# Encoder block on eight cores: in the channel mixer's steps the down unit is split ahead of the gated row, and a modulation row is summed at the step's end

## The chip, the cores and the metric

The kernel runs on the eight cores of one Trainium2 chip. Cores 0 to 3 lie on one die, cores 4 to 7 on the other. There is no exchange between cores: each computes the 256 of 2048 positions that are its own. The metric is the device time of the slowest core in microseconds (us).

## The reference

One layer on `x` (1, 2048, 1024) in float32, with a modulation vector from `c`. All weights come from HBM.

```
mod = silu(c) @ w_ada + b_ada ; sh1, sc1, gt1, sh2, sc2, gt2 = split(mod, 6)
h = rms_norm(x) * (1 + sc1) + sh1
... state-space head and pooling head on h @ w_in, joined, @ w_out -> mixed
x = x + gt1 * mixed
h = rms_norm(x) * (1 + sc2) + sh2
v, g = split(h @ w_up, 2)                      # 1024 -> 2 x 2816
g = causal_dwconv(g, w_conv, b_conv)           # width 3, per channel
x = x + gt2 * ((silu(g) * v) @ w_down)         # 2816 -> 1024
return rms_norm(x, g_norm_final)
```

The change lies in the last part, the channel mixer.

## The kernel before

**Layout.** Features lie on the 128 partitions, a core's 256 positions (and two before them) along the free axis. The 2816 hidden features are 22 tiles of 128 (NF = 22), and the channel mixer runs over them in 22 *steps* j = 0 to 21. A step needs three weight *units* of 128 x 1024 float32 (512 KB): the gate unit g(j), the value unit v(j) and the down unit d(j).

**Split weights.** A float32 product is made of three fp32r products. Each unit goes through a ring of four buffers: SyncE loads `w_raw` (`load_unit`), ScalarE casts it to `w_h` (`unit_high`, the row at L529), VectorE subtracts to get the rest `w_l` (`unit_low`, L1030). A cast waits until TensorE has finished with the unit that had the slot four units before; a load waits for the low half of the unit four before. The units come in the order g0, v0, g1, v1, d0, g2, v2, d1, g3, v3, d2 and so on, d21 last; the same split is made of the activations (`h_h`, `h_l`, `hid_h`, `hid_l`).

**A step.** TensorE makes the gate product of tile j (`up`, 24 matmuls at L1351 to L1353), the value product (24), and then the down product of tile j - 1 (`down`, 24 at L1754), which adds into four PSUM banks over all steps. From the gate product ScalarE makes small "ties" (L739, L741) and VectorE norms it (`gate_n`, L1311) and convolves it (L1313 to L1315); ScalarE applies silu (L748) and copies the value's tie (L750); VectorE norms the value (`value_n`, L1322) and multiplies (`hid_f`, the gated row, L1326); ScalarE casts it (`hid_h`, L754), and VectorE subtracts (`hid_l`, L1328). The down product of the step waits for `hid_l` and for the low half of d(j).

**The order by hand.** Each engine runs one list of instructions in the order of the code; semaphores join the lists. Where the units' casts and subtractions stand in a step is set by `ring_units(j)`, in three places: `before` (v(j+1), behind the ties on ScalarE and behind the convolution on VectorE), `behind` (d(j)) and `last` (g(j+2)), both at the step's end.

**The modulation row.** In steps 3 to 10 VectorE also sums one raw tile of `w_ada` against silu(c) (`mod_tile`, L1212, 128 x 1024) for the gate gt2. SyncE loads these tiles (`load_mac`) into two buffers, in its one queue just ahead of a value unit, and a third load waits until the first tile is used.

**The start of the mixer.** `first_gate` begins the gate product of step 0 while the last block of x is still normed: the sum of squares of block 7 (`norm_sum`, L1693) stands among these matmuls. VectorE makes the norm row from it (L881 to L891), without which no convolution starts.

Of the kernel before, what the change touches and what calls it, by code (L numbers as in the profile page):

```python
# [28 lines left out]
KD = D // P  # L29
# [17 lines left out]
NF = D_FF // P  # L47
# [36 lines left out]
def unit_g(j):  # L84
    return U_FF + (0 if j == 0 else 3 * j - 1)


def unit_v(j):
    return unit_g(j) + 1


def unit_d(j):
    return U_FF + (3 * j + 4 if j < NF - 1 else 3 * NF - 1)


def ring_units(j):

    before = [unit_v(j + 1)] if 0 < j < NF - 1 else []
    behind = [unit_d(j)] if j < NF - 1 else []
    last = [unit_g(j + 2)] if j < NF - 2 else [unit_d(NF - 1)] if j == NF - 2 else []  # L100
    return before, behind, last


# [19 lines left out]
def build(nc, I):  # L123
# [40 lines left out]
    def col(name, i=0, n=1):  # L164
        a = COLS[name][0] + i
        return cols[:, a:a + n]
# [115 lines left out]
    def lo_of(u):  # L282

        return ring_lo, u + 1

    def used(u):

        if u < U_GLU:
            return p_mm, u + 1
        if u < U_OUT:  # L290
            return g_mm, 2 * (u - U_GLU) + 2
        if u < U_FF:
            return out_mm, u - U_OUT + 1
        j = next(j for j in range(NF) if u in (unit_g(j), unit_v(j), unit_d(j)))
        return {unit_g(j): up_g, unit_v(j): up_v, unit_d(j): down_mm}[u], j + 1
# [20 lines left out]
    def mac_slot(n):  # L316
        return MAC_SLOT[n] if n < 3 * KD else n % 2
# [4 lines left out]
    def mac_landed(n):  # L322

        i = mac_sem(n)
        return ld_mac[i], 16 * sum(mac_sem(k) == i for k in range(n + 1))
# [142 lines left out]
    def _(act):  # L468
# [56 lines left out]
        def unit_high(u):  # L525
            act.wait_ge(ld_raw[u % NR], 16 * (u // NR + 1))
            if u >= NH:
                act.wait_ge(*used(u - NH))
            A.copy(wh[u % NH][:], raw[u % NR][:]).then_inc(ring_hi, 1)  # L529
# [205 lines left out]
        for j in range(NF):  # L735
            before, behind, last = ring_units(j)
            t, g, v = ties[j % 2], ps[j % 2], ps[2 + j % 2]
            act.wait_ge(up_g, j + 1)
            A.activation(t[:, 0:1], g[:, MT:MT + 1], ACT.Identity, scale=conv_sum[:, j:j + 1], bias=col("conv", 3 * NF + j))  # L739
            for i in range(HALO):  # L740
                last_tie = A.mul(t[:, 2 + i:3 + i], g[:, MT:MT + 1], halo_off[:, i:i + 1])  # L741
            last_tie.then_inc(tie_r, 1)
            for u in before:
                unit_high(u)
            act.wait_ge(conv_r, j + 1)
            if j >= 2:
                act.wait_ge(hid_f, j - 1)
            A.activation(sg[j % 2][:], cv[j % 2][:], ACT.Silu).then_inc(silu_r, 1)  # L748
            act.wait_ge(up_v, j + 1)
            A.copy(t[:, 1:2], v[:, OWN:OWN + 1]).then_inc(tie_r, 1)  # L750
            act.wait_ge(hid_f, j + 1)
            if j >= 2:
                act.wait_ge(down_mm, j - 1)
            A.copy(ah[j % 2][:], hf[j % 2][:]).then_inc(hid_hi, 1)  # L754
            for u in behind + last:
                unit_high(u)
        load_table(ACT.Sqrt, 2)
        for k in range(KD):
# [92 lines left out]
    def _(dve):  # L851
# [174 lines left out]
        def unit_low(u):  # L1026
            dve.wait_ge(ring_hi, u + 1)
            if u >= NH:
                dve.wait_ge(*used(u - NH))
            TT(wl[u % NH][:], raw[u % NR][:], wh[u % NH][:].bitcast(F32), ALU.subtract).then_inc(ring_lo, 1)  # L1030
# [118 lines left out]
        def pool_edge():  # L1149
# [3 lines left out]
        behind = {1: [(x_low, 11)], 3: [(x_low, 12)], 4: [(early_map, 0)], 5: [(window_start, 8, 12)],  # L1153
                  6: [(window_end, 8, 12, 4), (u_out, 8), (x_low, 13), (early_map, 1)],
                  7: [(u_out, 9), (early_map, 2)], 8: [(u_out, 10), (early_map, 3)], 9: [(x_low, 14), (u_out, 11)], 11: [(window_start, 12, 14)],
                  12: [(window_end, 12, 14, 5), (x_low, 15), (u_out, 12)], 13: [(u_out, 13)]}
# [18 lines left out]
        for r in range(8):  # L1175
            dve.wait_ge(ld_its[r // 4], 32)
            dve.wait_ge(st_mm, r + 1)
            for g in range(4 * r, 4 * r + 4):
                src = ps[r % 4][:, g % 4 * P:(g % 4 + 1) * P]
                STT(us[:, 0, g, :], src, 1.0, it[:, g].rearrange("p t h -> p (t h)"), ALU.mult, ALU.mult, accum_out=red[:, 0, g:g + 1])  # L1180
                last = STT(its[:, g], src, 1.0, its[:, g], ALU.mult, ALU.mult, accum_out=red[:, 1, g:g + 1])
# [24 lines left out]
        def mod_tile(n):  # L1206

            if n == 3 * KD:
                dve.wait_ge(c_ready, 1)
            dve.wait_ge(*mac_landed(n))  # L1210
            t, c = mraw[mac_slot(n)][:], MODS[n // KD] * KD + n % KD
            STT(t, t, 1.0, csl2[:], ALU.mult, ALU.mult, accum_out=modc[:, c:c + 1]).then_inc(mac_used, 1)  # L1212

        def mod_out(i):

            if i == 3:
                dve.wait_ge(mac_used, KD)
            else:
                dve.wait_ge(part_out, i + 2)
            src = modc[:, MODS[i] * KD:(MODS[i] + 1) * KD]  # L1220
            if i == 1:
                STT(a2[:], src, 1.0, col("g_ffn", 0, KD), ALU.add, ALU.mult).then_inc(a2_ready, 1)
            elif i == 3:
                L(TT(gt2[:], src, col("b_ada", MODS[i] * KD, KD), ALU.add))
# [77 lines left out]
        for j in range(NF):  # L1302
            c, g, v = cv[j % 2][:], ps[j % 2], ps[2 + j % 2]
            a, t = ga[j % 2], ties[j % 2]
            before, behind, last = ring_units(j)

            dve.wait_ge(up_g, j + 1)
            if j >= 2:
                dve.wait_ge(silu_r, j - 1)
            dve.wait_ge(tie_r, 2 * j + 1)  # L1310
            L(TT(a[:], g[:, 0:MT], norm, ALU.mult))  # L1311
            L(TT(a[:, 0:HALO], a[:, 0:HALO], t[:, 2:2 + HALO], ALU.add))
            L(TS(c, a[:, 0:OWN], col("conv", j), t[:, 0:1], ALU.mult, ALU.add))  # L1313
            L(STT(c, a[:, 1:1 + OWN], col("conv", NF + j), c, ALU.mult, ALU.add))
            STT(c, a[:, 2:2 + OWN], col("conv", 2 * NF + j), c, ALU.mult, ALU.add).then_inc(conv_r, 1)  # L1315
            for u in before:
                unit_low(u)
            if 3 <= j < 3 + KD:
                mod_tile(3 * KD + j - 3)
            dve.wait_ge(up_v, j + 1)  # L1320
            dve.wait_ge(tie_r, 2 * j + 2)
            L(TT(va[j % 2][:], v[:, 0:OWN], norm[:, HALO:], ALU.mult))  # L1322
            dve.wait_ge(silu_r, j + 1)
            if j >= 2:
                dve.wait_ge(hid_lo, j - 1)
            STT(hf[j % 2][:], va[j % 2][:], t[:, 1:2], sg[j % 2][:], ALU.add, ALU.mult).then_inc(hid_f, 1)  # L1326
            dve.wait_ge(hid_hi, j + 1)
            TT(al[j % 2][:], hf[j % 2][:], ah[j % 2][:].bitcast(F32), ALU.subtract).then_inc(hid_lo, 1)  # L1328
            for u in behind + last:
                unit_low(u)  # L1330
        mod_out(3)

        for k in range(KD):
# [14 lines left out]
    def _(pe):  # L1348
        def three(out, sh, sl, mh, ml, first, last):

            T.matmul(out, sh, mh, start=first, stop=False)  # L1351
            T.matmul(out, sh, ml, start=False, stop=False)  # L1352
            return T.matmul(out, sl, mh, start=False, stop=last)  # L1353
# [194 lines left out]
        for r in range(8):  # L1548
            if r >= 4:
                pe.wait_ge(st_red, r - 3)  # L1550
            for g in range(4 * r, 4 * r + 4):
                for h in range(HALVES):
                    last = T.matmul(ps[r % 4][:, g % 4 * P:(g % 4 + 1) * P], ee[:, h, g, :], us[:, h, g, :], start=h == 0, stop=h == 1)  # L1553
            last.then_inc(st_mm, 1)

        for r in range(NG8):
            if r >= 2:
                pe.wait_ge(ut_ev, r - 1)
            for g in range(8 * r, 8 * r + 8):
                last = T.transpose(ps[6 + r % 2][:, g % 8 * 64:(g % 8 + 1) * 64], us[FLIP0:P, 1, g, :], ident[FLIP0:P, FLIP0:P])  # L1560
# [3 lines left out]
        for r in range(8):  # L1564
            if r >= 2:
                pe.wait_ge(isb_ev, r - 1)
            for g in range(4 * r, 4 * r + 4):
                last = T.transpose(ps[4 + r % 2][:, g % 4 * P:(g % 4 + 1) * P], it[:, g].rearrange("p t h -> p (t h)"), ident[:])
# [83 lines left out]
        for b in range(KS):  # L1652
            pe.wait_ge(y_act, 2 * b + 2)
            for t in range(CH):
                last = T.transpose(ps[YT_BANK[b]][:, t * NC:(t + 1) * NC], yh[:, t, b * P:(b + 1) * P], ident[0:NC, 0:NC])
# [12 lines left out]
        for t in range(KS):  # L1668
            u = U_GLU + t
# [3 lines left out]
            for part in range(2):  # L1673
                for k in range(KS):
                    c = slice(k * 2 * P + part * P, k * 2 * P + (part + 1) * P)
                    y = [a[:, k].rearrange("p c t -> p (c t)")[:, CH - HALO:] for a in (yth, ytl)]
                    last = three(ps[GLU_BANK[t % 2] + part][:, 0:MT], wh[u % NH][:, c], wl[u % NH][:, c], *y, k == 0, k == KS - 1)
# [13 lines left out]
        def norm_sum(k):  # L1691
            pe.wait_ge(x1_sq, k + 1)
            T.matmul(ps[4][:, 0:MT], ones[:], sqb[k % 2][:], start=k == 0, stop=k == KD - 1, skip_group_check=True).then_inc(n_mm, 1)  # L1693
# [41 lines left out]
        def first_gate():  # L1735

            pe.wait_ge(*lo_of(unit_g(0)))
            pe.wait_ge(h_lo, KD)
            for k in range(KD - 1):
                up_part(0, 0, k)  # L1740
                if k == 2:
                    norm_sum(KD - 1)
            pe.wait_ge(h_lo, KD + 1)
            up_part(0, 0, KD - 1).then_inc(up_g, 1)
# [25 lines left out]
        for k in range(KD):  # L1770
            pe.wait_ge(x1_sq, KD + k + 1)
            for i in range(OWN // P):
                last = T.matmul(ps[1][:, i:i + 1], fsq[:, k, i * P:(i + 1) * P], ones[:, 0:1],
                                start=k == 0 and i == 0, stop=k == KD - 1, skip_group_check=True)
# [76 lines left out]
```

## Time and profile before

| What | Value |
|---|---|
| Median of 3 runs | 529.01 us (528.58 to 530.9) |
| The profiled execution | 532.14 us, of which the slowest core's span is 530.6 us |
| Spans of the eight cores | 521.6 to 530.6 us |
| TensorE busy (slowest core) | 478.6 us, 90% of the span |
| VectorE busy | 372.5 us, 70% |
| ScalarE busy | 233.4 us, 44% |
| DMA | 88.52 MB, mean 167 GB/s |

The profile is of one execution; its own time lies 3.13 us above the median. A share of busy time is a mean over stages: in the channel mixer, which takes the last 220 us, TensorE is busy nearly all the time. The profile also shows the clock that TensorE was granted, as a share of full speed; it differs between cores and between stretches.

### The profile page before, as it was taken

The page shows a single profiled execution, that of the slowest core. Times are in us where ns is not written, and L with a number is a line of the kernel's source. Part 1 is how long each engine was busy: PE and PEld are TensorE (multiplying, and loading weights), DVE is VectorE, ACT ScalarE, POOL GpSimd, SP SyncE. Part 2 cuts the span into 40 slices and gives each one's busy share as a digit, 9 for nine tenths or more (in the row PEclk, how much of TensorE's full clock was granted, in tenths as well). Part 3 has the DMA queues.
Part 4 walks back from the last instruction along what each step waited for, and adds up shares of the span by engine and source line. Part 5 has one row for each costly group of instructions (what it writes and reads, how often), then busy time and mean ns, then how long its engine had stood idle before and what let it go on. Part 6 is the DMA issues. An engine that isn't in the chain of part 4 may idle for free.

```text
span 530.6 us, 10581 instructions; the slowest of 8 cores (521.6 to 530.6 us)
## 1 busy us (share of the span) xinstructions
PE 478.6 (90%) x3510; PEld 414.6 (78%) x3510; DVE 372.5 (70%) x782; ACT 233.4 (44%) x453; POOL 42.7 (8%) x80
## 2 busy tenths in 40 slices
PE   3599979869997897898979997999999999999993
PEld 0266647659866795487767997999999999999993
DVE  4887347798599798356164577778878777777763
ACT  1362284811553505136244555445344454545353
POOL 2000000000000195435000000000000000000000
PEclk9989999979899999798879999888888989898985
DMA  7997432310420556369996233675765556454402
GB/s 216 335 309 259 133 104 60 116 42 22 115 63 2 133 148 201 103 165 325 337 338 230 98 112 119 223 254 166 271 200 202 181 174 202 166 183 146 142 1 81
DMA packets 28870, 88.52 MB, mean 167 GB/s; under 512 B 6864, under 2 KB 8016, under 8 KB 28304
## 3 DMA queue, kind: packets, MB, share of 16 engines
q1 hardware_dynamic: 26160, 86.72, 51.0%
q10 hardware_dynamic: 2656, 1.12, 0.8%
q8 instruction: 29, 0.48, 0.4%
q14 instruction: 25, 0.20, 0.2%
HBM read 83.50 MB, written 1.05 MB: 159 GB/s over the span
## 4 chain that ended last, share of the span: by engine, by line
PE 71%; DVE 11%; issue 6%; DMA 5%; ACT 4%; SPq 1%; DVEq 1%; ACTq 0%
PE bank L1754 13%; PE bank L1351 11%; PE bank L1353 10%; PE bank L1352 10%; PE bank L1457 4%; PE bank L1458 4%; DMA w_raw<-units 3%; PE bank L1464 3%; PE bank L1553 3%; PE bank L1404 1%; PE bank L1361 1%; PE bank L1582 1%; PE bank L1586 1%; ACT w_h L529 1%; PE bank L1516 1%
## 5 line engine op out<-in xcount | busy, mean ns | idle before, releaser
L1030 DVE TENSOR_TENSOR w_l<-w_raw,w_h 128x1024 fp32r<-128x1024 f32 x82 | 98.9, 1226 | 33.1 <-ACT w_h L529 33.0
L1351 PE MATMUL bank<-h_h,w_h 128*128 128x260 f32 (+1 forms) x352 | 104.7, 297 | 0.3 <-DVE h_l L1278 0.3
L1353 PE MATMUL bank<-h_h,w_l 128*128 128x260 f32 (+1 forms) x352 | 104.5, 297 | 0.0
L1352 PE MATMUL bank<-h_l,w_h 128*128 128x260 f32 (+1 forms) x352 | 104.3, 296 | 0.0
L529 ACT CAST w_h<-w_raw 128x1024 fp32r<-128x1024 f32 x82 | 83.6, 1046 | 27.1 <-PE bank L1353 16.2
L1351 PEld LDWEIGHTS bank<-h_h,w_h 128*128 128x128 f32 x352 | 73.5, 209 | 0.7 <-issue 0.6
L1352 PEld LDWEIGHTS bank<-h_l,w_h 128*128 128x128 f32 x352 | 73.5, 209 | 0.0
L1353 PEld LDWEIGHTS bank<-h_h,w_l 128*128 128x128 f32 x352 | 73.5, 209 | 0.0
L1754 PE MATMUL bank<-hid_h,w_h 128*128 128x256 f32 x176 | 52.8, 300 | 2.9 <-DVE w_l L1030 2.9
L1457 PE MATMUL bank<-wu_h,x_h 128*128 128x512 f32 x120 | 52.6, 438 | 0.2
L1754 PE MATMUL bank<-hid_l,w_h 128*128 128x256 f32 x176 | 52.6, 299 | 0.0
L1754 PE MATMUL bank<-hid_h,w_l 128*128 128x256 f32 x176 | 52.5, 298 | 0.0
L1458 PE MATMUL bank<-wu_l,x_h 128*128 128x512 f32 x120 | 47.9, 399 | 0.0
L1754 PEld LDWEIGHTS bank<-hid_h,w_h 128*128 128x128 f32 x176 | 37.4, 212 | 3.2 <-issue 3.0
L1754 PEld LDWEIGHTS bank<-hid_h,w_l 128*128 128x128 f32 x176 | 37.4, 213 | 0.0
L1754 PEld LDWEIGHTS bank<-hid_l,w_h 128*128 128x128 f32 x176 | 37.4, 213 | 0.0
L748 ACT ACTIVATE silu<-conv 128x256 f32<-128x256 f32 x22 | 9.2, 418 | 51.3 <-DVE conv L1315 51.3
L1464 PE MATMUL bank<-wu_h,x_l 128*128 128x512 f32 x120 | 31.7, 400 | 0.0
L1457 PEld LDWEIGHTS bank<-wu_h,x_h 128*128 128x128 f32 x120 | 23.1, 192 | 9.4 <-issue 6.2
L754 ACT CAST hid_h<-hid_f 128x256 fp32r<-128x256 f32 x22 | 8.9, 407 | 47.2 <-DVE hid_f L1326 47.2
L1464 PEld LDWEIGHTS bank<-wu_h,x_l 128*128 128x128 f32 x120 | 22.3, 191 | 5.2 <-issue 0.8
L939 DVE TENSOR_TENSOR x_l<-x_raw,x_h 128x1024 fp32r<-128x1024 f32 x16 | 19.6, 1222 | 9.0 <-ACT x_h L473 8.3
(324 smaller groups left out, 935.3 us busy)
## 6 DMA issues: line engine op xcount, KB each, us to landing
w_raw<-units SPq DMA_DIRECT2D x82, 512.0 KB, 4.3
mod_raw<-w_adr SPq DMA_DIRECT2D x24, 512.0 KB, 11.3
ada<-w_adr SPq DMA_DIRECT2D x16, 512.0 KB, 11.3
x_raw<-xu SPq DMA_DIRECT2D x16, 512.0 KB, 4.5
mod_raw<-w_ada SPq DMA_DIRECT2D x8, 512.0 KB, 4.8
x_own<-xo SPq DMA_DIRECT2D x2, 1120.0 KB, 12.5
wu_raw<-wu SPq DMA_DIRECT2D x4, 512.0 KB, 17.1
it_swapped<-it SPq DMA_DIRECT2D x4, 512.0 KB, 7.2
```

The costliest lines, as they stand in the source:

```text
L529: A.copy(wh[u % NH][:], raw[u % NR][:]).then_inc(ring_hi, 1)
L748: A.activation(sg[j % 2][:], cv[j % 2][:], ACT.Silu).then_inc(silu_r, 1)
L939: TT(xl[n % 2][:], xraw[n % 2][:], xh[n % 2][:].bitcast(F32), ALU.subtract).then_inc(x_lo, 1)
L1030: TT(wl[u % NH][:], raw[u % NR][:], wh[u % NH][:].bitcast(F32), ALU.subtract).then_inc(ring_lo, 1)
L1351: T.matmul(out, sh, mh, start=first, stop=False)
L1352: T.matmul(out, sh, ml, start=False, stop=False)
L1353: return T.matmul(out, sl, mh, start=False, stop=last)
L1457: T.matmul(o, xh[n % 2][:, k], wuh[:, k], start=k == 0, stop=False)
L1458: T.matmul(o, xh[n % 2][:, k], wul[:, k], start=False, stop=False)
L1464: last = T.matmul(o, xl[n % 2][:, k], wuh[:, k], start=False, stop=k == KD - 1)
L1553: last = T.matmul(ps[r % 4][:, g % 4 * P:(g % 4 + 1) * P], ee[:, h, g, :], us[:, h, g, :], start=h == 0, stop=h == 1)
L1754: last = T.matmul(o, s[u % NH][:, ks], m[j % 2][:], start=j == 0 and k % 2 == 0 and n == 0, stop=j == NF - 1 and n == 2, skip_group_check= ...
```

## The change

On ScalarE and VectorE the down unit's split moves ahead. ScalarE casts d(j) right behind the copy of the value's tie, ahead of the cast of the gated row; VectorE subtracts d(j)'s low half right behind the gated row `hid_f`, ahead of `hid_l`. The modulation row moves from ahead of `value_n` to the end of the step. The last down unit, d(21), moves from the end of step 20 to step 21, behind that step's convolution. And the sum of squares of block 7 stands behind the first of the eight blocks of the first gate product instead of behind the third. Nothing is added or removed.

```
 def ring_units(j):
-    before = [unit_v(j + 1)] if 0 < j < NF - 1 else []
+    before = [unit_v(j + 1)] if 0 < j < NF - 1 else [unit_d(NF - 1)] if j == NF - 1 else []
     behind = [unit_d(j)] if j < NF - 1 else []
-    last = [unit_g(j + 2)] if j < NF - 2 else [unit_d(NF - 1)] if j == NF - 2 else []
+    last = [unit_g(j + 2)] if j < NF - 2 else []
...
             A.copy(t[:, 1:2], v[:, OWN:OWN + 1]).then_inc(tie_r, 1)
+            for u in behind:
+                unit_high(u)
             act.wait_ge(hid_f, j + 1)
...
-            for u in behind + last:
+            for u in last:
                 unit_high(u)
...
-            if 3 <= j < 3 + KD:
-                mod_tile(3 * KD + j - 3)
             dve.wait_ge(up_v, j + 1)
...
             STT(hf[j % 2][:], va[j % 2][:], t[:, 1:2], sg[j % 2][:], ALU.add, ALU.mult).then_inc(hid_f, 1)
+            for u in behind:
+                unit_low(u)
             dve.wait_ge(hid_hi, j + 1)
             TT(al[j % 2][:], hf[j % 2][:], ah[j % 2][:].bitcast(F32), ALU.subtract).then_inc(hid_lo, 1)
-            for u in behind + last:
+            for u in last:
                 unit_low(u)
+            if 3 <= j < 3 + KD:
+                mod_tile(3 * KD + j - 3)
...
                 up_part(0, 0, k)
-                if k == 2:
+                if k == 0:
                     norm_sum(KD - 1)
```

Behind the edits the line numbers are two (VectorE) or four (TensorE) higher.

VectorE in step 3, the first with a modulation row, from the low half of v(4) (`w_l_184`) to the next step's first row. Before: d(3) is `w_l_185`, g(5) is `w_l_186`.

```order
L1030 TENSOR_TENSOR w_l_184<-w_raw_176,w_h_180 128x1024
L1212 SCALAR_TENSOR_TENSOR mod_raw_188,mod<-mod_raw_188,c_silu_202 128x1024
L1322 TENSOR_TENSOR value_n_233<-bank,row_211 128x256
L1326 SCALAR_TENSOR_TENSOR hid_f_225<-value_n_233,ties_235,silu_223 128x256
L1328 TENSOR_TENSOR hid_l_229<-hid_f_225,hid_h_227 128x256
L1030 TENSOR_TENSOR w_l_185<-w_raw_177,w_h_181 128x1024
L1030 TENSOR_TENSOR w_l_186<-w_raw_178,w_h_182 128x1024
L1311 TENSOR_TENSOR gate_n_230<-bank,row_211 128x258
```

And of the change, the same place:

```order
L1032 TENSOR_TENSOR w_l_184<-w_raw_176,w_h_180 128x1024
L1322 TENSOR_TENSOR value_n_233<-bank,row_211 128x256
L1326 SCALAR_TENSOR_TENSOR hid_f_225<-value_n_233,ties_235,silu_223 128x256
L1032 TENSOR_TENSOR w_l_185<-w_raw_177,w_h_181 128x1024
L1330 TENSOR_TENSOR hid_l_229<-hid_f_225,hid_h_227 128x256
L1032 TENSOR_TENSOR w_l_186<-w_raw_178,w_h_182 128x1024
L1214 SCALAR_TENSOR_TENSOR mod_raw_188,mod<-mod_raw_188,c_silu_202 128x1024
L1313 TENSOR_TENSOR gate_n_230<-bank,row_211 128x258
```

The low half of d(3) now stands between the gated row and `hid_l`, and the modulation row behind the low half of g(5).

ScalarE in the same step, from silu to the next step's ties. Before:

```order
L748 ACTIVATE silu_223<-conv_221 128x256
L750 COPY ties_235<-bank 128x1
L754 CAST hid_h_227<-hid_f_225 128x256
L529 CAST w_h_181<-w_raw_177 128x1024
L529 CAST w_h_182<-w_raw_178 128x1024
L739 ACTIVATE ties_234<-bank,cols,conv_sum 128x1
```

And of the change, the same rows:

```order
L748 ACTIVATE silu_223<-conv_221 128x256
L750 COPY ties_235<-bank 128x1
L529 CAST w_h_181<-w_raw_177 128x1024
L756 CAST hid_h_227<-hid_f_225 128x256
L529 CAST w_h_182<-w_raw_178 128x1024
L739 ACTIVATE ties_234<-bank,cols,conv_sum 128x1
```

The cast of d(3) (`w_h_181`) has passed the cast of the gated row; that of g(5) stays behind it.

VectorE at the last step, where d(21) is `w_l_185`. Before, from the end of step 20 to the last `hid_l`:

```order
L1328 TENSOR_TENSOR hid_l_228<-hid_f_224,hid_h_226 128x256
L1030 TENSOR_TENSOR w_l_184<-w_raw_176,w_h_180 128x1024
L1030 TENSOR_TENSOR w_l_185<-w_raw_177,w_h_181 128x1024
L1311 TENSOR_TENSOR gate_n_231<-bank,row_211 128x258
...
L1315 SCALAR_TENSOR_TENSOR conv_221<-gate_n_231,cols,conv_221 128x256
L1322 TENSOR_TENSOR value_n_233<-bank,row_211 128x256
L1326 SCALAR_TENSOR_TENSOR hid_f_225<-value_n_233,ties_235,silu_223 128x256
L1328 TENSOR_TENSOR hid_l_229<-hid_f_225,hid_h_227 128x256
```

And of the change:

```order
L1032 TENSOR_TENSOR w_l_184<-w_raw_176,w_h_180 128x1024
L1330 TENSOR_TENSOR hid_l_228<-hid_f_224,hid_h_226 128x256
L1313 TENSOR_TENSOR gate_n_231<-bank,row_211 128x258
...
L1317 SCALAR_TENSOR_TENSOR conv_221<-gate_n_231,cols,conv_221 128x256
L1032 TENSOR_TENSOR w_l_185<-w_raw_177,w_h_181 128x1024
L1322 TENSOR_TENSOR value_n_233<-bank,row_211 128x256
L1326 SCALAR_TENSOR_TENSOR hid_f_225<-value_n_233,ties_235,silu_223 128x256
L1330 TENSOR_TENSOR hid_l_229<-hid_f_225,hid_h_227 128x256
```

The low half of d(21) has moved from ahead of the last convolution to behind it, ahead of the last `value_n`.

## Rows read from the trace of the kernel before

**Rows 1.** All cores: time from first to last instruction, mean granted TensorE clock.

```profile
core 3: 530.6 us, clock 0.897
...
core 5: 523.0 us, clock 0.953
```

**Rows 2.** Stretches, core 3: length, busy us of PE, PEld, DVE, ACT, POOL, clock, DMA, GB/s.

```profile
331.00:418.00 87.00, 87.00 (x659) 86.95 (x657) 69.45 (x117) 39.11 (x85) 0.00 (x0) 0.82 0.62 212
418.00:517.00 99.00, 99.00 (x769) 98.88 (x769) 72.78 (x125) 46.93 (x99) 0.00 (x0) 0.87 0.45 150
```

**Rows 3.** The same view of core 5.

```profile
331.00:418.00 87.00, 80.95 (x657) 79.45 (x657) 69.28 (x116) 38.71 (x83) 0.00 (x0) 0.99 0.61 209
```

**Rows 4.** Chain that ended last, core 3: start, length, work that set the end.

```profile
319.67 0.50 DVE hid_f L1326
320.56 1.05 ACT w_h L529
321.77 1.24 DVE w_l L1030
...
341.57 3.20 PE bank L1754 x24
351.17 3.20 PE bank L1754 x24
...
418.07 2.98 PE bank L1754 x24
...
510.83 6.42 PE bank L1754 x48
```

**Rows 5.** Timeline of TensorE, core 3: start, duration, line, tiles [idle before <- releaser].

```profile
313.05 0.28 PE L1351 MATMUL bank<-h_h,w_h 128*128 128x258 f32 x1
...
313.41 0.28 PE L1351 MATMUL bank<-h_h,w_h 128*128 128x258 f32 x1
...
323.25 0.36 PE L1754 MATMUL bank<-hid_h,w_h 128*128 128x256 f32 x1 [2.86 <-DVE w_l L1030]
```

**Rows 6.** Timeline of VectorE, core 3: the norm row's start and the last step.

```profile
310.10 0.43 DVE L881 TENSOR_SCALAR row<-bank 128x258 f32<-128x258 f32 x1 [0.55 <-PE bank L1693]
...
511.59 0.42 DVE L1322 TENSOR_TENSOR value_n<-bank,row 128x256 f32<-128x256 f32 x1 [0.72 <-ACT ties L750]
...
513.40 0.42 DVE L1328 TENSOR_TENSOR hid_l<-hid_f,hid_h 128x256 fp32r<-128x256 f32 x1 [0.65 <-ACT hid_h L754]
```

**Rows 7.** Timeline of VectorE, core 5: steps with and without a modulation row.

```profile
351.52 0.43 DVE L1328 TENSOR_TENSOR hid_l<-hid_f,hid_h 128x256 fp32r<-128x256 f32 x1 [0.65 <-ACT hid_h L754]
352.54 2.36 DVE L1030 TENSOR_TENSOR w_l<-w_raw,w_h 128x1024 fp32r<-128x1024 f32 x2 [0.59 <-ACT w_h L529]
...
358.25 1.22 DVE L1212 SCALAR_TENSOR_TENSOR mod_raw<-mod_raw,c_silu 128x1024 f32<-128x1024 f32 x1
...
361.19 0.43 DVE L1328 TENSOR_TENSOR hid_l<-hid_f,hid_h 128x256 fp32r<-128x256 f32 x1 [0.65 <-ACT hid_h L754]
...
426.64 0.43 DVE L1328 TENSOR_TENSOR hid_l<-hid_f,hid_h 128x256 fp32r<-128x256 f32 x1 [0.65 <-ACT hid_h L754]
...
435.18 0.43 DVE L1328 TENSOR_TENSOR hid_l<-hid_f,hid_h 128x256 fp32r<-128x256 f32 x1 [0.65 <-ACT hid_h L754]
```

**Rows 8.** Waits of TensorE, core 5, from 280 us: total, times, longest.

```profile
PE bank L1754 <- DVE w_l L1030: 8.8, 8, 2.9
PE bank L1754 <- DVE hid_l L1328: 3.0, 1, 3.0
```

**Rows 9.** Waits of ScalarE, core 3, from 309 to 517 us.

```profile
ACT hid_h L754 <- DVE hid_f L1326: 47.2, 22, 2.9
```

**Rows 10.** Timeline of SyncE's queue, core 3.

```profile
350.47 0.38 SPq L372 DMA_DIRECT2D mod_raw<-w_ada  x1
351.18 8.86 SPq L360 DMA_DIRECT2D w_raw<-units  x3
```

**Rows 11.** DMA issues of the page: count, size, median us to landing.

```profile
w_raw<-units SPq DMA_DIRECT2D x82, 512.0 KB, 4.3
```

## The prediction

> **What bounds the kernel now.** I read the spans and granted clocks of all cores first, then the stretches of the channel mixer on one core of each die, then the chain that ended last, then the two engines beside TensorE on that chain, and last the waits. The core that sets the time is core 3: 530.6 us at a mean clock of 0.897, where core 5 on the other die needs 523.0 us at 0.953 [rows 1]. From 331 to 517 us core 3 has TensorE busy for 186.00 of 186 us, at a clock of 0.82 and then 0.87 [rows 2]; core 5, at 0.99, is busy for only 80.95 of the first 87 us [rows 3]. So two limits lie almost on top of each other here, and the reader should see both.
>
> On core 3 the limit is TensorE at its granted clock. The chain that ended last passes from one down product to the next: 9.60 us from 341.57 to 351.17 us and 169.26 us for the 18 steps from 341.57 to 510.83 us, 9.40 each [rows 4]. At full clock three matmuls of a step start every 0.36 us [rows 5]; a step has 24 such threes, so it would take 8.64 us.
>
> On core 5 the limit is VectorE. Its hid_l rows stand 9.67 us apart (351.52 to 361.19 us) while a step holds a raw modulation row, and 8.54 us apart (426.64 to 435.18 us) afterwards [rows 7]. In each of these loops VectorE waits 0.65 us for ScalarE's hid_h and then 0.59 us for ScalarE's next cast, 1.24 us in which it does nothing [rows 7]. TensorE of core 5 waits 8.8 us in all for low halves and 3.0 us for the last hid_l [rows 8]. On core 3 the same VectorE loop is hidden, since 9.60 us of throttled matmuls hardly undercut 9.67 us.
>
> Every step has one more cost, at its start: TensorE stands idle for 2.86 us before the first down product at 323.25 us, released by a low half on VectorE [rows 5].
>
> **The change part by part.** *Down unit ahead of the gated row.* ScalarE now casts unit d of step j right behind the value tie, before hid_h, and VectorE subtracts its low half between hid_f and hid_l. No instruction is added: per step one cast of 1.05 us and one subtraction of 1.24 us move [rows 4]. The cast needs its raw unit and the end of the value product, no more, so it fills time in which ScalarE waits for hid_f, 47.2 us over 22 steps or 2.1 us each [rows 9]; without that cover it would put 1.05 us in front of hid_h. VectorE's subtraction fills the wait for hid_h, and hid_h and the cast of the next gate unit run under it, so both waits go: 9.67 - 1.24 = 8.43 us with a modulation row, 8.54 - 1.24 = 7.30 us without. Both lie below 8.64 us. On cores like 5 TensorE becomes the bound at any clock; on core 3, where TensorE never waited after the first down product, this alone gives nothing but the start.
>
> *The start.* The chain there is hid_f at 319.67, the cast at 320.56, the subtraction from 321.77, and the down product at 323.25 us [rows 4, 5]. Two pieces shorten it. The sum of squares of the last block is issued two blocks earlier, six matmuls or 0.72 us by the 0.36 us for three; VectorE waited 0.55 us for it before the first norm row [rows 5, 6], and it has a low half to do until then, so I take 0.5 us. Then the cast is done before hid_f ends. From hid_f, now at 319.17 us, the order is 0.50 us for itself, 1.24 us for the subtraction, 0.42 us for hid_l, some 0.1 us between them, and 0.25 us from VectorE to TensorE: about 321.5 us instead of 323.25, a gain of **1.75 us**. The bounds are 0.5 us (the cast is not ready, so nothing but the sum moves) and 2.86 us, the whole wait.
>
> *The modulation row at the step's end.* The same 1.2 us row of VectorE work (the step from 358.25 us) moves behind the last low half [rows 7]. Nothing on TensorE asks for it. But SyncE loads the next raw row only when a row is used, and the next value unit stands behind it in the same queue: 350.47 us for the row, 351.18 us for the unit [rows 10]. Both will now go out about 1.2 + 0.7 = 1.9 us after the gate unit's subtraction instead of at once. A unit lands 4.3 us after its issue [rows 11], so it is there 6.2 us after that subtraction, and ScalarE wants it one step later, 8.64 us at the earliest. Cost nothing, with 2.4 us of cover; past that, each us would be a us of a step, eight times.
>
> *The last down unit.* It leaves the end of step 20 and stands between the convolution and the value row of step 21. There VectorE waited 0.72 us for ScalarE before value_n at 511.59 us, and hid_l at 513.40 us came just in time for the last down product [rows 6]. The subtraction takes the wait's place and is longer: 1.24 minus 0.72, and with the overlap of neighbouring instructions (they start 1.14 us apart where the row is 1.22) between 0.3 and 0.5 us. I take **0.35 us lost**; the bounds are 0 and 1.24 us.
>
> *The eight steps with a modulation row.* From 341.57 to 418.07 us they take 76.50 us on core 3, 9.56 each [rows 4], and the VectorE loop of 9.67 us would not have let them run much faster. With that loop shorter, the clock decides what is gained. The bounds are 9.60 us (the clock these steps were granted), which gives -0.3 us, and 8.64 us (full), which gives 7.4 us. The nearest row is that of the ten steps behind them on the same core, where the loop was not in the way: 418.07 to 510.83 us, 9.28 each [rows 4]. With it the eight steps take 74.2 us, a gain of **2.3 us**. For it speaks also that the timed runs are faster than the profiled one, which a better clock would explain, and in such runs the 9.67 us would be the limit.
>
> Sum: 1.75 - 0.35 + 2.3 = 3.7 us. The profiled execution took 532.14 us, 3.13 us over the median of 529.01; taken from the median, 525.3 us.
>
> **A rule that speaks against it.** Core 3 held 0.82 while it was dense [rows 2], a clock between the two levels of 1.2 and 2.4 GHz. The Trainium skill, "TensorE: Matmul & The Clock Gate", section "Seeing it yourself", tells of a current limiter that takes a die to 13/16 of the clock under dense matmuls on several cores and holds it there. By it, cores that lose their waits would not run faster, die 1, which ran 0.99 here [rows 3], would join die 0, and the sum would be that of rival (b), 531.1 us instead of 525.3. The trace agrees on the ratio on core 3 and not on its lasting, since that core rose to 0.87 later while TensorE was never idle.
>
> **The rivals.** (a) *The clock of the slowest core holds in the eight steps.* They stay at 9.60 us, and only the ends move: 1.75 - 0.35 - 0.3 = 1.1 us, 527.9 us. For it: core 3 was busy throughout, so no wait of VectorE can have slowed it. Against it: the timed runs were faster, and what the clock does there is not the kernel's order alone.
>
> (b) *Slower: the clock falls for good.* Once no wait interrupts the stream, the slowest core gets 9.60 us in all 18 steps, 172.8 instead of 169.3 us, 3.5 us lost; with the ends, 2.1 us slower, 531.1 us. If the first steps, at clock 1.00 now, fall too, 2 x 0.96 more: 533.0 us. It decides as soon as the mean step passes 9.40 + 1.4/18 = 9.48 us.
>
> (c) *The clock is freed.* All 18 steps at 8.64 us: 169.3 - 155.5 = 13.8 us, with the ends 15.2 us, 513.8 us. Core 5 shows such steps without modulation rows. Between this and the forecast everything is possible; six tenths of the 13.8 us give 519.3 us.
>
> (d) *The change doesn't shorten the loop*, because unit d's raw data or its cast, or a value unit behind a modulation row, is late and VectorE waits there instead. Then 528.5 us (the earlier sum alone), or 531.7 us and more where such a late unit costs 0.4 us in each of eight steps (3.2 us). ScalarE's 2.1 us per step and the cover of 2.4 us speak against it.
>
> **How the numbers follow.** A measurement of this kernel tells about 0.5% (2.6 us) from no change. The forecast, 525.3 us, gets 0.36 (its own range 523.5 to 526.4); (a) 0.32; (c), anything under 523.5, 0.15; (b) 0.11, two thirds of it under 531.7; (d) 0.06. Faster is the forecast and (c), 0.51. Slower is the third of (b) that passes 531.7 and half of (d), 0.07. The same is (a), the rest of (b) and the rest of (d), 0.42. The range runs from the six tenths of (c), 519.3 us, to just above (b), 531.3 us; outside lie some 0.08 below and 0.09 above.
>
> **What would show it.** The hid_l rows of a fast core 8.6 us apart in modulation steps instead of 9.67, and the two VectorE waits for ScalarE gone; TensorE's wait before the first down product 1.0 to 1.3 us; no wait for low halves on any core; a wait below 1 us before the last down product; the step of the slowest core near 9.3 us. I am wrong if the clock of the slowest core moves, either way, by more than the waits are worth, or if TensorE waits for a value unit that came late behind a modulation row.

## The result, and the profile after

The change takes 514.09 us (median of 4 runs, 513.45 to 531.96), the kernel before beside it 529.45 us (4 runs, 528.58 to 530.9). The ratio is 0.9703, with a 95% interval of 0.967 to 0.9736: some 15 us faster, below the range that was given. One of the four runs (531.96 us) had one die at a clock of 0.87 to 0.92; it and such runs of the experiments are left out of every ratio.

Cores of the change, span and mean granted clock. The profiled execution took 513.45 us.

```profile
core 3: 510.9 us, clock 0.958
...
core 5: 511.9 us, clock 0.956
```

Core 3, at 0.897 in the profile of before [rows 1], is now like core 5, and so are the others (0.954 to 0.968). A stretch of the channel mixer on core 5 (length, busy us of the engines, clock, DMA share, GB/s):

```profile
331.00:418.00 87.00, 87.00 (x730) 87.00 (x730) 76.63 (x131) 45.41 (x93) 0.00 (x0) 1.00 0.75 239
```

This answers to [rows 2, 3]. In the same 87 us TensorE now makes 730 matmuls where core 5 made 657 and core 3 659, and it does so at full clock and without a gap, on all eight cores. The chain that ended last, core 5 of the change (start, length, work):

```profile
327.63 2.88 PE bank L1758 x24
...
482.55 2.88 PE bank L1758 x24
```

From 327.63 to 482.55 us stand 18 steps, 8.61 us each; on core 3 of before they took 9.40 [rows 4]. VectorE of core 5 in one step with a modulation row (start, duration, tiles, idle time before and what ended it):

```profile
349.12 0.42 DVE L1330 TENSOR_TENSOR hid_l<-hid_f,hid_h 128x256 fp32r<-128x256 f32 x1
349.74 1.23 DVE L1032 TENSOR_TENSOR w_l<-w_raw,w_h 128x1024 fp32r<-128x1024 f32 x1 [0.20 <-ACT w_h L529]
350.88 1.22 DVE L1214 SCALAR_TENSOR_TENSOR mod_raw<-mod_raw,c_silu 128x1024 f32<-128x1024 f32 x1
...
356.52 1.22 DVE L1032 TENSOR_TENSOR w_l<-w_raw,w_h 128x1024 fp32r<-128x1024 f32 x1
357.66 0.42 DVE L1330 TENSOR_TENSOR hid_l<-hid_f,hid_h 128x256 fp32r<-128x256 f32 x1
```

The subtraction at 356.52 us lies where VectorE waited 0.65 us for `hid_h`; that wait is gone and the wait for the next cast is 0.20 instead of 0.59 us [rows 7]. The `hid_l` rows stand 8.54 us apart instead of 9.67, with the modulation row still in the step. What each engine waits for says which of the two is ahead (waits of core 5 of the change: total, times, longest), first TensorE from 280 us on, then VectorE from 309 us on:

```profile
PE bank L1758 <- DVE hid_l L1330: 1.6, 2, 0.9
```

```profile
DVE gate_n L1313 <- ACT ties L741: 11.8, 11, 2.5
DVE w_l L1032 <- ACT w_h L529: 4.0, 18, 0.6
```

TensorE has no wait for a low half left, 8.8 us in all before, and of the 1.6 us for `hid_l`, 0.93 stand before the last product, 3.0 before [rows 8]. In the eight steps with a modulation row VectorE's 8.54 us are its own pace, just under TensorE's 8.61; in most steps without a row it waits for the ties of the next gate product (11 waits, none from 335 to 410 us), so there TensorE sets the pace and VectorE is ahead.

**Where the 15 us lie.** Five rows of TensorE's timeline on core 5 of before: the first matmul of the first down product, of the third and of the eleventh (between these two lie the eight steps with a modulation row), and the first and the last one of the last product.

```profile
317.35 0.36 PE L1754 MATMUL bank<-hid_h,w_h 128*128 128x256 f32 x1 [2.86 <-DVE w_l L1030]
...
334.67 0.39 PE L1754 MATMUL bank<-hid_h,w_h 128*128 128x256 f32 x1
...
412.08 0.35 PE L1754 MATMUL bank<-hid_h,w_h 128*128 128x256 f32 x1 [0.85 <-DVE w_l L1030]
...
504.61 0.55 PE L1754 MATMUL bank<-hid_h,w_h 128*128 128x256 f32 x1 [3.02 <-DVE hid_l L1328]
...
509.66 0.41 PE L1754 MATMUL bank<-hid_h,w_l 128*128 128x256 f32 x1
```

And the same five on core 5 of the change:

```profile
318.79 0.36 PE L1758 MATMUL bank<-hid_h,w_h 128*128 128x256 f32 x1 [0.69 <-DVE hid_l L1330]
...
336.07 0.28 PE L1758 MATMUL bank<-hid_h,w_h 128*128 128x256 f32 x1
...
404.93 0.28 PE L1758 MATMUL bank<-hid_h,w_h 128*128 128x256 f32 x1
...
494.96 0.35 PE L1758 MATMUL bank<-hid_h,w_h 128*128 128x256 f32 x1 [0.93 <-DVE hid_l L1330]
...
497.77 0.28 PE L1758 MATMUL bank<-hid_h,w_l 128*128 128x256 f32 x1
```

The wait before the first down product fell from 2.86 us (the same on core 3 [rows 5]) to 0.69: 2.2 us. The eight steps took 412.08 - 334.67 = 77.4 us (9.68 each) and take 404.93 - 336.07 = 68.9 us: 8.6 us. From the first to the last down product it was 504.61 - 317.35 = 187.3 us and is 494.96 - 318.79 = 176.2 us: 11.1 us, of which 8.6 are these eight steps, 2.1 the wait before the last product (3.02 to 0.93) and 0.4 the other steps. From the first to the last matmul of the last product it was 509.66 - 504.61 = 5.05 us and is 2.81: 2.2 us on this core, 1.3 to 1.5 on the other three of its die.

That makes 15.5 us in the mixer of core 5. The medians differ by 15.4; they are of each run's slowest core, so that the two agree this well says little. The span of core 5 itself fell by 11.1 us only, from 523.0 to 511.9, because its first down product starts later here (318.79 us) although its wait is shorter: what lies ahead of the mixer took 3.6 us more. The cores scatter there: the first down product starts at 316.49 to 323.25 us before and at 310.58 to 318.79 in the change.

The wait before the last product goes with VectorE's lead. The `hid_l` ahead of the last starts 2.84 us before its product on core 5 of before (495.72 to 498.56) and 4.81 us in the change (486.18 to 490.99).

### The profile page after: what moved, and what is told of

It reads as the page before. It is cut to its first block, busy times and chain, and to the rows that moved or that the text cites. A ratio compares the mean times of both kernels' runs of the same rounds, so it can differ in the third digit from the quotient of the medians.

```text
span 511.9 us, 10581 instructions; the slowest of 8 cores (502.5 to 511.9 us)
## 1 busy us (share of the span) xinstructions
PE 461.8 (90%) x3510; PEld 396.4 (77%) x3510; DVE 371.1 (72%) x782; ACT 235.2 (46%) x453; POOL 42.4 (8%) x80
## 4 chain that ended last, share of the span: by engine, by line
PE 70%; DVE 13%; issue 6%; ACT 5%; DMA 4%; DVEq 1%; SPq 0%; ACTq 0%
PE bank L1758 12%; PE bank L1355 10%; PE bank L1357 10%; PE bank L1356 10%; PE bank L1461 4%; PE bank L1462 4%; DMA w_raw<-units 3%; PE bank L1468 3%; PE bank L1557 3%; PE bank L1365 2%; PE bank L1408 2%; PE bank L1586 1%; PE bank L1590 1%; ACT w_h L529 1%; PE bank L1520 1%
## 5 line engine op out<-in xcount | busy, mean ns | idle before, releaser
L1355 PE MATMUL bank<-h_h,w_h 128*128 128x260 f32 (+1 forms) x352 | 99.7, 283 | 0.3 <-DVE h_l L1280 0.3
L1357 PE MATMUL bank<-h_h,w_l 128*128 128x260 f32 (+1 forms) x352 | 99.5, 283 | 0.0
L1356 PE MATMUL bank<-h_l,w_h 128*128 128x260 f32 (+1 forms) x352 | 98.8, 281 | 0.0
L1355 PEld LDWEIGHTS bank<-h_h,w_h 128*128 128x128 f32 x352 | 66.3, 188 | 0.7 <-issue 0.6
L1356 PEld LDWEIGHTS bank<-h_l,w_h 128*128 128x128 f32 x352 | 66.3, 188 | 0.0
L1357 PEld LDWEIGHTS bank<-h_h,w_l 128*128 128x128 f32 x352 | 66.1, 188 | 0.0
L1758 PEld LDWEIGHTS bank<-hid_h,w_h 128*128 128x128 f32 x176 | 33.8, 192 | 2.0 <-issue 2.0
L1758 PEld LDWEIGHTS bank<-hid_h,w_l 128*128 128x128 f32 x176 | 33.7, 191 | 0.0
L1758 PEld LDWEIGHTS bank<-hid_l,w_h 128*128 128x128 f32 x176 | 33.7, 191 | 0.0
L1462 PEld LDWEIGHTS bank<-wu_l,x_h 128*128 128x128 f32 x120 | 23.1, 192 | 3.5 <-issue 0.2
```

What stands on the lines that cost most here:

```text
L1462: T.matmul(o, xh[n % 2][:, k], wul[:, k], start=False, stop=False)
L1758: last = T.matmul(o, s[u % NH][:, ks], m[j % 2][:], start=j == 0 and k % 2 == 0 and n == 0, stop=j == NF - 1 and n == 2, skip_group_check= ...
```

## The experiments

Two theories. **V**: VectorE's loop of 9.67 us set the pace of the eight modulation steps on all cores in the timed runs, and the change cut the loop. **C**: TensorE's granted clock set it, as core 3's profile suggests, and the change came with a better clock.

The kernel before took 529.88 us (median of 25 runs) beside the first four experiments told here and 528.95 us (11 runs) beside the other four.

**The start alone.** Before, with the new order in step 0 only, and the early sum of squares.

```
+            for u in behind if j == 0 else []:
+                unit_high(u)
             act.wait_ge(hid_f, j + 1)
...
+            for u in behind if j == 0 else []:
+                unit_low(u)
             dve.wait_ge(hid_hi, j + 1)
...
-            for u in behind + last:
+            for u in (behind if j else []) + last:
...
-                if k == 2:
+                if k == 0:
```

> Theory V (VectorE's loop of 9.67 and 8.54 us set the pace of the timed runs of before; the change cut the loop below TensorE's 8.6 us). Theory C (TensorE's granted clock set the pace; the shorter idle time ahead of the first down product, or fewer waits, kept the clock up). This kernel has the order of before in steps 1 to 21 and the order of the change in step 0 alone, with the early sum of squares. V: only the wait at the start shrinks, 1.75 us, and the loop gives even that back in part: 527 to 529 us, hid_l rows 9.67 and 8.54 us apart. C: with the short idle time the clock stays at 1.00 and the steps take 8.6 us: 514 to 517 us.

It took 526.37 us (525.5 to 527.46), ratio 0.9942 (0.9926 to 0.9958). TensorE, waits, then the first down product:

```profile
PE bank L1758 <- DVE w_l L1032: 6.7, 8, 0.9
PE bank L1758 <- DVE hid_l L1332: 3.6, 2, 2.9
```

```profile
318.57 0.36 PE L1758 MATMUL bank<-hid_h,w_h 128*128 128x256 f32 x1 [0.69 <-DVE hid_l L1332]
```

The start has its whole gain, 2.2 us of wait, and the waits of the later steps stay; `hid_l` rows stand 9.68 and 8.53 us apart on this core (2). The interval makes the start worth 2.2 to 3.9 of the 15 us.

**Down unit ahead, nothing else.** Before, with both halves of d(j) moved in every step; modulation row, last unit and sum of squares as before. The last two lines stand on both engines.

```
+            for u in behind:
+                unit_high(u)
             act.wait_ge(hid_f, j + 1)
...
+            for u in behind:
+                unit_low(u)
             dve.wait_ge(hid_hi, j + 1)
...
-            for u in behind + last:
+            for u in last:
```

> Only the down unit's cast and low half move ahead of the gated row, in all steps; the modulation row, the last down unit and the sum of squares stand as before. V: the two waits of VectorE, 1.24 us a step, are gone, the loop is 8.4 us with a modulation row, so nearly the whole gain is here: 514 to 517 us. C: the same time, if fewer waits keep the clock up; the rows tell (V: hid_l 8.4 to 8.6 us apart). If the modulation row's place matters, 518 to 522 us.

Its five runs took 514.04 to 528.04 us. The ratio, 0.9724 (0.9672 to 0.9775), rests on two of them, 514.04 and 514.6 us. VectorE of core 0, and TensorE's wait for it:

```profile
352.08 0.42 DVE L1332 TENSOR_TENSOR hid_l<-hid_f,hid_h 128x256 fp32r<-128x256 f32 x1
352.71 1.23 DVE L1032 TENSOR_TENSOR w_l<-w_raw,w_h 128x1024 fp32r<-128x1024 f32 x1 [0.20 <-ACT w_h L529]
...
360.63 0.42 DVE L1332 TENSOR_TENSOR hid_l<-hid_f,hid_h 128x256 fp32r<-128x256 f32 x1
```

```profile
PE bank L1758 <- DVE hid_l L1332: 2.0, 2, 1.4
```

The loop is 8.55 us and nearly the whole gain is there. The row's new place and the last unit's are not needed for it. The longer of the two waits, 1.41 us, is that before the first down product; the change has 0.69 there. So of the 2.2 us at the start the move of d(0) gave some 1.45 and the early sum of squares some 0.7.

**Modulation row at the end, nothing else.**

```
-            if 3 <= j < 3 + KD:
-                mod_tile(3 * KD + j - 3)
             dve.wait_ge(up_v, j + 1)
...
                 unit_low(u)
+            if 3 <= j < 3 + KD:
+                mod_tile(3 * KD + j - 3)
```

> Only the modulation row moves to the step's end. V: the row costs VectorE the same 1.2 us there and the two waits stay, so the loop stays 9.67 us: 528 to 530 us, no change. A rival that the row delayed the gated row and so the down product: 520 to 525 us.

It took 529.92 us, ratio 1.0002 (0.9978 to 1.0025), with a loop of 9.68 us. Its profiled execution has two cores on the same order, one at full and one at a low clock, whose first down products start within 0.5 us (321.24 and 320.78 us; cores 3 and 5 of before lie 5.9 us apart). Stretches of the two, core 0 first, and then their spans:

```profile
331.00:418.00 87.00, 81.98 (x676) 80.89 (x675) 68.99 (x117) 38.50 (x81) 0.00 (x0) 1.00 0.67 219
...
331.00:418.00 87.00, 87.00 (x654) 87.00 (x654) 68.89 (x116) 39.32 (x81) 0.00 (x0) 0.81 0.67 215
```

```profile
core 0: 527.4 us, clock 0.950
...
core 5: 526.3 us, clock 0.906
core 6: 525.4 us, clock 0.959
```

Core 5 at 0.81 shows TensorE 100% busy, core 0 at 1.00 shows 94%. Core 5 made 654 matmuls in the stretch and core 0 676, 3% more at a clock that was 23% higher, and the spans don't tell the two apart. In the steps with a row core 5's down products start 9.60 us apart without a wait, core 0's 9.67 with one: in this order the low clock mostly fills the waits for VectorE, and a full clock gains little.

**The gate unit's subtraction twice.** The change, with 128 x 1024 more of VectorE work in each of the steps that have a gate unit; `spare` is a new tile.

```
             for u in last:
+                dve.wait_ge(ring_hi, u + 1)
+                dve.wait_ge(*used(u - NH))
+                L(TT(spare[:], raw[u % NR][:], wh[u % NH][:].bitcast(F32), ALU.subtract))
                 unit_low(u)
```

> The change, with the gate unit's subtraction made twice in every step, the first time into a spare tile: 1.2 to 1.4 us of VectorE work put back where 1.24 us of waits went. V: the loop is 9.6 to 9.8 us again in the eight steps with a modulation row and about 8.6 us in the others, so 8 to 9 us come back less what VectorE is ahead: 519 to 525 us. C: TensorE waits for nothing new at the start, the clock stays at 1.00 and VectorE's idle time takes the work: 514 us.

It took 533.27 us (median), ratio to before 1.0071 (1.0037 to 1.0105). On core 6, the stretch, two rows of VectorE and TensorE's wait:

```profile
341.00:420.00 79.00, 70.34 (x575) 68.95 (x574) 69.74 (x110) 34.15 (x72) 0.00 (x0) 1.00 0.62 206
```

```profile
356.49 0.42 DVE L1331 TENSOR_TENSOR hid_l<-hid_f,hid_h 128x256 fp32r<-128x256 f32 x1
...
366.50 0.42 DVE L1331 TENSOR_TENSOR hid_l<-hid_f,hid_h 128x256 fp32r<-128x256 f32 x1
```

```profile
PE bank L1359 <- DVE w_l L1033: 10.5, 10, 1.5
```

Slower than was expected by V: the added row lengthened the loop by 1.47 us and not by 1.2 to 1.4, to 10.01 us with a modulation row and 8.87 without, so all 18 steps lie above 8.61 us and not eight alone. With a clock of 1.00 the gain is gone; C falls.

**A short modulation row.** Before, with only 8 of the row's 1024 elements summed.

```
-            STT(t, t, 1.0, csl2[:], ALU.mult, ALU.mult, ...)
+            STT(t[:, 0:8], t[:, 0:8], 1.0, csl2[:, 0:8], ALU.mult, ALU.mult, ...)
```

> The kernel before, with the modulation row summed over 8 of its 1024 elements (what is left out: the rest of the sum for the last gate), so that it costs VectorE 0.1 instead of 1.2 us in eight steps. All waits for ScalarE stay. V: the loop of those steps falls from 9.67 to 8.5 us, at TensorE's pace: 8 to 9 us gained, 520 to 522 us. C: VectorE's work doesn't matter, 529 to 530 us.

It took 518.52 us, ratio 0.9808 (0.9765 to 0.9851), some 10 us less, without any move.

```profile
352.73 0.42 DVE L1328 TENSOR_TENSOR hid_l<-hid_f,hid_h 128x256 fp32r<-128x256 f32 x1 [0.65 <-ACT hid_h L754]
...
359.46 0.16 DVE L1212 SCALAR_TENSOR_TENSOR mod_raw<-mod_raw,c_silu 128x8 f32<-128x8 f32 x1
361.34 0.43 DVE L1328 TENSOR_TENSOR hid_l<-hid_f,hid_h 128x256 fp32r<-128x256 f32 x1 [0.65 <-ACT hid_h L754]
```

```profile
PE bank L1754 <- DVE w_l L1030: 2.9, 1, 2.9
...
PE bank L1754 <- DVE hid_l L1328: 2.0, 1, 2.0
```

The loop is 8.61 us with both of the old waits in it, and the waits for low halves within the steps are gone; the start's 2.9 us stands. Taking 1.06 us of loop from each of eight steps is worth 8.5 us; this is V, shown on the order of before. The time is some 2 us below what was expected. On core 0, which is shown, the wait before the last product is 2.0 us instead of 3.0, and that product took 2.82 us at a clock of 1.00, where the four cores of die 1 took 4.10 to 5.05 us before.

**ScalarE's half alone.** Before, with only the cast of d(j) moved.

```
+            for u in behind:
+                unit_high(u)
             act.wait_ge(hid_f, j + 1)
...
-            for u in behind + last:
+            for u in last:
```

> Only ScalarE's half of the move: the down unit is cast ahead of the gated row, while VectorE subtracts both units behind hid_l as before. V: VectorE's wait of 0.59 us for the cast goes, the wait of 0.65 us for hid_h stays; the loop is 9.1 us with a modulation row and at TensorE's pace without: 8 x 0.6 us gained, 524 to 526 us. C: 529 to 530 us. A rival that the cast alone is what counts: 514 to 516 us.

It took 517.18 us, ratio 0.9777 (0.974 to 0.9815), far more gain than expected. VectorE of core 7, and the first matmuls of three of its down products, the first one's among them:

```profile
320.33 0.43 DVE L1330 TENSOR_TENSOR hid_l<-hid_f,hid_h 128x256 fp32r<-128x256 f32 x1 [0.60 <-ACT hid_h L756]
...
354.46 0.43 DVE L1330 TENSOR_TENSOR hid_l<-hid_f,hid_h 128x256 fp32r<-128x256 f32 x1 [0.65 <-ACT hid_h L756]
...
363.45 0.43 DVE L1330 TENSOR_TENSOR hid_l<-hid_f,hid_h 128x256 fp32r<-128x256 f32 x1 [0.65 <-ACT hid_h L756]
...
408.41 0.43 DVE L1330 TENSOR_TENSOR hid_l<-hid_f,hid_h 128x256 fp32r<-128x256 f32 x1 [0.65 <-ACT hid_h L756]
```

```profile
322.15 0.36 PE L1756 MATMUL bank<-hid_h,w_h 128*128 128x256 f32 x1 [2.17 <-DVE w_l L1032]
...
358.14 0.28 PE L1756 MATMUL bank<-hid_h,w_h 128*128 128x256 f32 x1
...
410.26 0.35 PE L1756 MATMUL bank<-hid_h,w_h 128*128 128x256 f32 x1 [0.18 <-issue]
```

One wait went and the loop is 9.00 us, 0.39 above TensorE's step, as was reckoned. But the expectation made every such step cost that. Where the product waits for its low half, as the first one does, it starts 1.82 us behind the start of `hid_l` (320.33 to 322.15 us). At 354.46 us the distance is 3.68 us, so VectorE is 1.86 us ahead; at 408.41 us it is 1.85 us, and the lead is used up. VectorE had built it in the steps without a row and spent it in the eight with one, and TensorE lost some 0.5 us over these eight: 69.3 us, 340.92 to 410.26, for eight steps of 8.61. What counts is the loop's excess over the eight steps, less the lead; the other steps, with a loop of 7.85 us, then refill it. The ends gain too: on core 7 the wait before the first down product is 2.17 us and that before the last 0.60.

**VectorE's half alone.** Before, with only the subtraction moved, so that it still waits for a cast that stands behind `hid_h`.

```
+            for u in behind:
+                unit_low(u)
             dve.wait_ge(hid_hi, j + 1)
...
-            for u in behind + last:
+            for u in last:
```

> Only VectorE's half of the move: the down unit's low half stands ahead of hid_l, while ScalarE still casts hid_h first and the unit behind it. V: VectorE now waits for hid_h and the cast in a row, some 1.6 us instead of 1.24; the loop grows to 10.0 and 8.9 us: 7 to 9 us slower, 536 to 539 us. C: 529 to 530 us.

It took 538.22 us, ratio 1.0169 (1.013 to 1.0208), as expected of V.

```profile
349.60 0.42 DVE L1330 TENSOR_TENSOR hid_l<-hid_f,hid_h 128x256 fp32r<-128x256 f32 x1
...
358.46 1.23 DVE L1030 TENSOR_TENSOR w_l<-w_raw,w_h 128x1024 fp32r<-128x1024 f32 x1 [1.67 <-ACT w_h L529]
359.60 0.42 DVE L1330 TENSOR_TENSOR hid_l<-hid_f,hid_h 128x256 fp32r<-128x256 f32 x1
```

The loop is 10.0 us (core 3). Alone, VectorE's move turns two waits of 0.65 and 0.59 us into one of 1.67; it needs the cast ahead of it, while the cast's move without it gave some 12 of the 15 us.

**The last unit back.** The change, with d(21) again at the end of step 20.

```
-    before = [unit_v(j + 1)] if 0 < j < NF - 1 else [unit_d(NF - 1)] if j == NF - 1 else []
+    before = [unit_v(j + 1)] if 0 < j < NF - 1 else []
...
-    last = [unit_g(j + 2)] if j < NF - 2 else []
+    last = [unit_g(j + 2)] if j < NF - 2 else [unit_d(NF - 1)] if j == NF - 2 else []
```

> The change with the last down unit back at the end of step 20. VectorE is no longer late there, so the subtraction fits in front of the last convolution, and the wait of TensorE for the last hid_l, 0.9 us, falls to about 0.5 us: 0.2 to 0.9 us under the change, 513 to 514 us. A rival that the end of step 20 is full (the cast waits for the down product of step 19): the convolution of step 21 is late and 0.5 to 1 us are lost.

It took 513.84 us, ratio 0.9701 (0.9664 to 0.9739); the change has 0.9703. The wait for `hid_l`, 1.3 us over two times where the change has 1.6, says that some 0.3 us are to be had, less than these runs can tell.

## Why the prediction was wrong

The mechanism was right and its size was not. The step that failed is the term "The eight steps with a modulation row": it was sized by core 3's granted clock, as if the timed runs had cores like it. A second term, the end of the mixer, had no gain where there was one.

**The eight steps.** The term said that "the clock decides what is gained" and took 9.28 us per step from core 3, 2.3 us in all. The runs showed steps of 8.61 us, on every core of the profiled execution of the change, and a gain of 8.6 us on a core at full clock. The run with the short row took 1.06 us of loop from each of the eight steps and says 8.5.

Its reading of core 3 holds for that execution: TensorE went at 9.60 us there and never waited, and VectorE's 9.67 only ate up its lead (the distance from `hid_l` to its product fell from 3.34 us at 338.06 to 2.83 us at 405.77 us). What failed is to carry this core over to the timed runs. In 20 of the 25 runs of before beside the first experiments every core had a mean clock of 0.94 to 0.97, and the time was 527.1 to 531.9 us. The prediction wrote that in such runs "the 9.67 us would be the limit", and did not put it into its sum, though its time was to be that of a median run.

**How the rows could have said so.** The two limits, 9.60 and 9.67 us, lie so close that the matmul counts agree: in the same 87 us core 3 at 0.82 made 659 and core 5 at 0.99 made 657 [rows 2, 3]. So a full clock was worth next to nothing in this order, and only what the change takes from VectorE's loop sets it free. Core 5's own rows priced that: 9.67 us against 8.64, 8.2 us in eight steps.

**The end.** The sum had only the loss of the last down unit there, 0.35 us. It put the 3.0 us for which core 5 waited for the last `hid_l` [rows 8] at nothing, since on core 3 `hid_l` came just in time, though "a wait below 1 us before the last down product" stood among its signs. The wait fell by 2.1 us, and the last product itself by 2.2 us on core 5.

**The loop.** "9.67 - 1.24 = 8.43": measured 8.54, VectorE's own pace. The first wait went whole, and 0.20 us of the second stays. The 7.30 us without a row were not reached as a pace, since VectorE is held to TensorE's 8.61 there by the ties.

**The start.** 1.75 us predicted, with 1.0 to 1.3 us of wait left; 2.2 us measured with 0.69 left. Right in kind, a little small. "Every step has one more cost" misreads it, though: the 2.86 us stand once, before the first down product.

**The modulation row's queue.** Costed at nothing; no wait of ScalarE or TensorE for a unit appears on core 5 of the change, and the run with this edit alone was at 1.0002.

**The last down unit.** 0.35 us lost, by the prediction; the run with it back waits 0.33 us less before the last product (0.60 where the change has 0.93).

**The rivals.** The time is that of (c), 513.8 us, which was given 0.15, by another cause than its name says: the clock of the slowest core was not freed by the change, in most runs of before it had not been low. That its number fits is luck: it took 13.8 us from 18 steps and 1.4 from the ends, where core 5 gained some 9 us in its steps and 6.5 at its ends. (a) and (b) both took the profile's clock for the kernel's. (d) would have shown long waits of VectorE for late units; in the eight steps only the 0.20 us for a cast are there.

**The rule on the limiter.** In the profiled execution of the change all eight cores had TensorE busy for the whole 87 us from 331 us on, at a granted clock of 1.00 each: the denser stream alone did not bring the clock down there. The Trainium skill, "TensorE: Matmul & The Clock Gate", section "Seeing it yourself", speaks of 13/16 for the whole die as long as such a load lasts. The trace agrees on the ratio where a low clock comes (0.81 on core 5 of the run with the row at the end), and differs in that it doesn't come in each such execution.

## What to carry to other kernels

When the profiled execution has cores at different clocks, price a term on the core at full clock too, and ask which of the two the timed runs are like. A TensorE that is 100% busy at a low clock can hide an engine of nearly the same pace beside it, and that engine bounds the cores at full clock. In a loop over engines, waits on the engine with the longest loop are worth their sum in every step, down to the next engine's pace, and the order of the pieces counts: the consumer may move only where its producer has moved before it. A loop that is a little too long costs nothing as long as a lead lasts, so count its excess over all steps and not in each.

## What the runs showed of the hardware that was not expected

A low clock can come on two cores of a die and leave the other two: in the run with the row at the end, cores 4 and 5 had 0.913 and 0.906 over their spans while cores 6 and 7 of the same die had 0.959. And a low granted clock lengthened the step by less than its ratio: at 0.87 core 3's step was 9.28 us [rows 2, 4], 1.08 of the 8.61 us at full clock and not 1/0.87 = 1.15; at 0.81, on core 5 of the run with the row at the end, it was 9.60 us with TensorE never idle, 1.11 and not 1.23.

The end of before had a second cost behind its wait, though not on every core. On core 5, behind 3.02 us without a matmul, the whole last down product ran at the lower of the two clock levels, 1.2 GHz (the stretch of that product):

```profile
504.60:510.00 5.40, 5.39 (x26) 5.40 (x26) 2.63 (x6) 2.97 (x8) 0.00 (x0) 0.50 0.00 0
```

The other three cores of its die waited as long, and their clock over that product was 0.60 to 0.65 (4.10 to 4.32 us). In the run with the start alone cores 1, 3 and 7 waited 3.00 us too and ran it at 1.00, in 2.8 us. So such a wait can cost the clock and need not. In the change the wait is 0.9 us on every core, and core 5 ran the product at the full 2.4 GHz.
